# A decoder layer on one core: seven places reordered or cut finer, and cached values taken in pairs of batches

### What is the reference?

```python
h = rmsnorm(x, norm_mix_g);  z = h @ w_in          # z: gq gk gv gg glr dq dk dv
log_a = log_sigmoid(glr @ w_gk2 + b_gk) / 16
o_g = per token: S = diag(a) S + k^T v; o = q S    # 4 heads, 64-token blocks
o_g = rmsnorm(o_g, gla_norm_g) * silu(gg)
o_d = (softmax(q1 k1^T) - lam * softmax(q2 k2^T)) v   # 4 heads, q and k rms-normed
x = x + concat(o_g, rmsnorm(o_d) * (1 - lambda_init)) @ w_out
x = x + relu(rmsnorm(x) @ w_up)**2 @ w_down        # w_up 1024 x 4096
```

### What does the change do?

Eight edits stand in the diff.

1. `split_after`: raw piece 13 is split at group 28 and no longer at group 27.
2. At group 21 DVE does `gkq(21)` and the tick's side work before it splits piece 11 (it did both splits first); SP loads one raw piece less at group 22, and makes up for it at group 23.
3. `spread_r`: the small third product goes to bank 3 instead of bank 5 and waits no longer for ACT's copy of bank 5.
4. `feed_first` on SP: the load of up tile t + 3 and the store of the low part of t + 1 are issued after the two ticks of up tile x, not before them; those of the last up tile of a group after down tick 1.
5. The last output: the last three pieces, four 128-column blocks each, are cut into two pieces of two blocks, in other banks. The last part of the samples is stored from ACT's own queue.
6. `feed_last`, v = 7: high and low part of x2 are made before the tile of `split_high` and `split_low`.
7. `cached_values` on SP: eight pages (two units) are loaded in two steps of four, every fourth tick, after one wait for the pair before. The page numbers are read into registers in the two steps ahead of them (`ask`).
8. `cached_values` on PE: units u - 1 and u follow each other directly at s = 2u + 3 for odd u, so s = 5, 9, 13 to 65. The totals stay at s = 11 + 8b.

```diff
 
-    table = {1: [4], 2: [5], 9: [6], 11: [7], 12: [8, 9], 21: [10, 11], 24: [12], 27: [13],
+    table = {1: [4], 2: [5], 9: [6], 11: [7], 12: [8, 9], 21: [10, 11], 24: [12], 28: [13],
              32: [14, 15], 33: [16], 35: [17], 41: [18, 19], 43: [20], 45: [21], 50: [22, 23]}
     return table.get(g, [])
...
                 m["late"]["sync"](sp)
-            while r < 24 and r - RAW < 4 + len([x for y in range(g) for x in split_after(y)]):
+            while r < 24 and r - RAW < 4 + len([x for y in range(g) for x in split_after(y)]) - (g == START["gv"] - 2):
                 weights(r)
...
             pe.matmul(ps[:, 6, :], m["ones"][:, :], dg[:, HALF:SEQ], start=True, stop=True).then_inc(r_spread, 1)
-            pe.wait_ge(rb_made, 1)
-            pe.matmul(ps[:, 5, 0:NS], m["ones"][0:NS, :], dg[0:NS, SEQ:NT], start=True, stop=True).then_inc(r_spread, 1)
+            pe.wait_ge(xg_made, NTILE + 1)
+            pe.wait_ge(xt_copied, NTILE + 1)
+            pe.matmul(ps[:, 3, 0:NS], m["ones"][0:NS, :], dg[0:NS, SEQ:NT], start=True, stop=True).then_inc(r_spread, 1)
 
         def turn_heads(z):
...
                 pe.wait_ge(xg_made, NTILE + 1)
+                pe.wait_ge(rb_made, 2)
             for h in range(H):
                 ins = pe.transpose(ps[:, turn_bank(z), h * P:(h + 1) * P], st[:, z % 2, h * P:(h + 1) * P],
                                    m["ident"][:, :])
...
                 beside(TICK[g])
             for r in split_after(g):
-                split_low(r)
+                if r != 11:
+                    split_low(r)
             if units_first:
...
                 low_rank(g)
             elif kind in ("gk", "gq"):
                 gkq(g)
+                if 11 in split_after(g):
+                    split_low(11)
                 if x[1] == 2:
                     gkq_sample(g)
...
+        def next_up(t):
+            load_up(t + 3)
+            if KT + 2 <= t + 1 < KT + FT * KEPT_GROUPS:
+                keep_low(t + 1)
+
...
         tick = 2 * KT
         for g in range(FGROUPS):
             for x in range(FT):
-                t = KT + FT * g + x
-                load_up(t + 3)
-                if KT + 2 <= t + 1 < KT + FT * KEPT_GROUPS:
-                    keep_low(t + 1)
                 beside(tick)
                 beside(tick + 1)
                 tick += 2
+                if x + 1 < FT:
+                    next_up(KT + FT * g + x)
             for o in range(KT):
                 beside(tick)
                 tick += 1
+                if o == 1:
+                    next_up(KT + FT * g + FT - 1)
...
-    pieces = [(0, 0, KT), (1, 0, KT), (2, PAIRS, KT), (3, PAIRS, KT), (4, PAIRS, KT), (2, 0, PAIRS), (4, 0, PAIRS), (3, 0, PAIRS)]
-    BY_DVE = (3, 0, PAIRS)
+    pieces = [(0, 0, KT), (1, 0, KT), (2, PAIRS, KT), (3, PAIRS, KT), (4, PAIRS, KT),
+              (2, 0, 2), (4, 0, 2), (3, 0, 2), (2, 2, PAIRS), (4, 2, PAIRS), (3, 2, PAIRS)]
+    BY_DVE, BY_ACT = (3, 2, PAIRS), (4, 2, PAIRS)
...
-        return (0, 1, 2)[t - 2] if k0 else (3, 4, 5)[t - 2]
+        return (3, 4, 5)[t - 2] if k0 == 0 else (0, 1, 2)[t - 2]
...
-        return ps[0:n, b, :]
+        return ps[0:n, b, 0:(k1 - k0) * P]
...
+        t, k0, k1 = piece
+        rows = a["y_sample"] if t == 4 else a["y_prompt"][HALF + t * P:HALF + (t + 1) * P, :]
+        return rows[:, k0 * P:k1 * P]
 
     def sync(sp):
...
-        def store_y(i):
-
-            t, k0, k1 = piece = pieces[i]
-            sp.wait_ge(*copied(piece))
-            rows = a["y_sample"] if t == 4 else a["y_prompt"][HALF + t * P:HALF + (t + 1) * P, :]
-            sp.dma_start(rows[:, k0 * P:k1 * P], piece_rows(piece)).then_inc(sem(f"y_out{i % 2}"), 16)
+        def store_y():
+            for i, piece in enumerate(pieces):
+                if piece != BY_ACT:
+                    sp.wait_ge(*copied(piece))
+                    sp.dma_start(rows_out(piece), piece_rows(piece)).then_inc(sem(f"y_out{i % 2}"), 16)
 
...
+                for i in (2, 3, 4):
+                    pe.wait_ge(*copied(pieces[i]))
                 for k in (2, 3):
                     pe.wait_ge(added, added_no(LAST, "P3", k))
-                    for i in (5, 6, 7):
+                    for i in (8, 9, 10):
                         turn(pieces[i], [k])
...
                 m["copy_yA"](1)
-            split_high(act, v + 2)
+            if v < KT - 1:
+                split_high(act, v + 2)
             if v == 1:
                 m["copy_yA"](2)
                 m["copy_yA"](3)
             act.wait_ge(x2_made, out_no(v, 1) + 1)
             act.activation(x2h[:, v, ALL], xt[:, v, ALL], ACT.Copy, scale=gain[:, KT + v:KT + v + 1]).then_inc(x2_high, 1)
+            if v == KT - 1:
+                split_high(act, v + 2)
             if v >= 2:
                 act.wait_ge(sq_added, row_no(v - 2))
             act.activation(sqt[:, v % 2, ALL], xt[:, v, ALL], ACT.Square).then_inc(sq_made, 1)
...
             if piece != BY_DVE:
                 copy_y(piece)
+        act.wait_ge(*copied(BY_ACT))
+        act.dma_start(rows_out(BY_ACT), piece_rows(BY_ACT)).then_inc(sem(f"y_out{pieces.index(BY_ACT) % 2}"), 16)
...
                     .then_inc(x2_made, 1)
-            split_low(dve, v + 2)
+            if v < KT - 1:
+                split_low(dve, v + 2)
             dve.wait_ge(x2_high, KT + v + 1)
             dve.scalar_tensor_tensor(x2l[:, v, ALL], xt[:, v, ALL], gain[:, KT + v:KT + v + 1], x2h[:, v, ALL].bitcast(FP32),
                                      ALU.mult, ALU.subtract).then_inc(x2_low, 1)
+            if v == KT - 1:
+                split_low(dve, v + 2)
         for g in range(FGROUPS):
             if g == 0:
...
             sp.wait_ge(sem(f"od_out{i}"), (96, 80, 80)[i])
         sp.wait_ge(sem("st_updated"), 4)
+        asked = {}
+
+        def ask(u):
+            for v in range(4 * u, 4 * u + 4):
+                asked[v] = sp.value_load(m["pages"][0:1, v:v + 1], min_val=0, max_val=NPOOL - 1)
+
         for s in range(STEPS):
-            u, j = divmod(s, 2)
-            if u < VALUE_UNITS:
-                if j == 0 and u >= VRING:
-                    sp.wait_ge(v_used, u - VRING + 1)
-                for v in (4 * u + 2 * j, 4 * u + 2 * j + 1):
+            u, j = divmod(s, 4)
+            u = 2 * u + j - 2
+            if j >= 2 and u < VALUE_UNITS:
+                if u < VRING:
+                    ask(u)
+                if u >= VRING:
+                    sp.wait_ge(v_used, u - u % 2)
+                for v in range(4 * u, 4 * u + 4):
                     if v == 7:
                         sp.wait_ge(v_added, 1)
-                    page = sp.value_load(m["pages"][0:1, v:v + 1], min_val=0, max_val=NPOOL - 1)
-                    sp.dma_start(vring[v % 8][:, :], a["cache_v"][bass.ds(page, 1), :, :].rearrange("a p n -> p (a n)"))\
+                    sp.dma_start(vring[v % 8][:, :], a["cache_v"][bass.ds(asked[v], 1), :, :].rearrange("a p n -> p (a n)"))\
                         .then_inc(v_in[u % VRING], 16)
+            elif j < 2 and u + 2 >= VRING and u + 2 < VALUE_UNITS:
+                ask(u + 2)
             yield
 
     def gpsimd(pool):
...
 
+        def unit(u):
+            b, l = divmod(u, 4)
+            pe.wait_ge(v_in[u % VRING], keys_in[u % VRING] + 64 * (u // VRING + 1))
+            if u == 0:
+                pe.wait_ge(sem("exp_made"), 4)
+                pe.wait_ge(sem("coef_made"), 1)
+            if l == 0 and b >= 2:
+                pe.wait_ge(v_added, b)
+            for g in range(4):
+                ins = pe.matmul(ps[32 * g:32 * g + 32, 2 + b % 2, :], sd[:, b, 4 * l:4 * l + 4, :].rearrange("p g h -> p (g h)"),
+                                vring[(4 * u + g) % 8][:, :], start=l == 0, stop=l == 3, tile_position=(0, 32 * g))
+            ins.then_inc(v_used, 1)
+
         for s in range(STEPS):
             u, j = divmod(s - 3, 2)
-            if j == 0 and 0 <= u < VALUE_UNITS:
-                b, l = divmod(u, 4)
-                pe.wait_ge(v_in[u % VRING], keys_in[u % VRING] + 64 * (u // VRING + 1))
-                if u == 0:
-                    pe.wait_ge(sem("exp_made"), 4)
-                    pe.wait_ge(sem("coef_made"), 1)
-                if l == 0 and b >= 2:
-                    pe.wait_ge(v_added, b)
-                for g in range(4):
-                    ins = pe.matmul(ps[32 * g:32 * g + 32, 2 + b % 2, :], sd[:, b, 4 * l:4 * l + 4, :].rearrange("p g h -> p (g h)"),
-                                    vring[(4 * u + g) % 8][:, :], start=l == 0, stop=l == 3, tile_position=(0, 32 * g))
-                ins.then_inc(v_used, 1)
+            if j == 0 and u % 2 and 0 <= u < VALUE_UNITS:
+                unit(u - 1)
+                unit(u)
             b, j = divmod(s - 11, 8)
             if j == 0 and 0 <= b < NS:
                 total(b)
...
                 run("sync", sp)
-                for i in range(8):
-                    m["store_yB"](i)
+                m["store_yB"]()
```

(12 more changed lines are left out.)

### What does the profiler show before the change?

The page is one execution under the profiler, slowest core; times in us unless marked ns, Lnnn a source line. Parts: engine busy times, 40 slices in busy tenths (PEclk is TensorE's granted clock), DMA queues, the critical chain, the costliest instruction groups (busy, mean ns, idle before and its releaser), DMA issues.

```text
span 1359.4 us, 23930 instructions
## 1 busy us (share of the span) xinstructions
PE 1343.5 (99%) x8605; PEld 1121.7 (83%) x8605; DVE 894.5 (66%) x1619; ACT 577.5 (42%) x1075; POOL 393.1 (29%) x395
## 2 busy tenths in 40 slices
PE   9999999999999999999999999999999999999998
PEld 8778778777777777787766777667999999999998
DVE  6469667746748777767666664444466665877785
ACT  7563333415545654632424341232454454344532
POOL 3648424445524435251000000000332211332030
PEclk9999999999999999999999999999999999999999
DMA  9467734454256475776667675872555565133301
GB/s 325 124 187 224 225 124 164 139 163 134 86 178 203 153 258 156 230 227 207 223 220 263 180 237 170 296 265 94 194 194 181 173 229 171 47 109 109 109 33 64
DMA packets 125832, 240.35 MB, mean 177 GB/s; under 512 B 13633, under 2 KB 46690, under 8 KB 125714
## 3 DMA queue, kind: packets, MB, share of 16 engines
q1 hardware_dynamic: 116514, 214.69, 48.6%
q10 hardware_dynamic: 9200, 24.13, 5.5%
HBM read 198.16 MB, written 40.62 MB: 176 GB/s over the span
## 4 chain that ended last, share of the span: by engine, by line
PE 85%; DVE 6%; DMA 3%; ACT 2%; issue 2%; SPq 1%; POOL 1%; ACTq 0%; DVEq 0%; POOLq 0%
PE ps L87 23%; PE ps L89 22%; PE ps L88 22%; PE ps L1557 2%; PE ps L1376 2%; PE ps L1594 2%; PE ps L3378 2%; DVE sd L3128 1%; PE ps L1578 1%; DMA kr<-in_cache_k 1%; DVE wl L830 1%; POOL kr L3143 1%; PE ps L425 1%; PE ps L1418 1%; PE ps L1792 1%
## 5 line engine op out<-in xcount | busy, mean ns | idle before, releaser
L3143 POOL TENSOR_TENSOR kr<-kr,qb 128x512 f32<-128x512 f32 x128 | 173.1, 1361 | 167.2 <-DVE sd L3128 115.8
L87 PE MATMUL ps<-x2hB,uw_h 128*128 128x264 f32 (+1 forms) x512 | 145.2, 284 | 0.6 <-DVE x2lB L2927 0.6
L88 PE MATMUL ps<-x2lB,uw_h 128*128 128x264 f32 (+1 forms) x512 | 144.7, 283 | 0.0
L89 PE MATMUL ps<-x2hB,uw_l 128*128 128x264 f32 (+1 forms) x512 | 144.5, 282 | 0.0
L87 PE MATMUL ps<-part_h,fh 128*128 128x264 f32 (+1 forms) x448 | 127.8, 285 | 0.0
L89 PE MATMUL ps<-part_h,fl 128*128 128x264 f32 (+1 forms) x448 | 127.0, 284 | 0.0
L88 PE MATMUL ps<-part_l,fh 128*128 128x264 f32 (+1 forms) x448 | 126.9, 283 | 0.0
L2912 DVE TENSOR_TENSOR xt<-xt,ps 128x264 f32<-128x264 f32 (+1 forms) x224 | 87.2, 420 | 35.9 <-PE ps L89 35.7
L3128 DVE TENSOR_REDUCE sd<-kr 128x8 f32<-128x512 f32 x128 | 84.8, 675 | 33.2 <-POOL kr L3143 33.1
L87 PE MATMUL ps<-uh,dh 128*128 128x512 f32 x256 | 104.9, 410 | 0.8 <-DVE xt L2231 0.8
L87 PE MATMUL ps<-x2hA,uw_h 128*128 128x512 f32 x256 | 105.2, 411 | 0.0
(11 more groups left out here) (392 smaller groups left out, 3411.0 us busy)
## 6 DMA issues: line engine op xcount, KB each, us to landing
kr<-in_cache_k SPq DMA_DIRECT2D x128, 256.0 KB, 3.2
raw_up<-in_w_up_units SPq DMA_DIRECT2D x64, 512.0 KB, 4.3
vr<-in_cache_v SPq DMA_DIRECT2D x128, 256.0 KB, 3.6
raw_dn<-in_w_down SPq DMA_DIRECT2D x32, 512.0 KB, 6.1
raw_dn<-in_w_down ACTq DMA_DIRECT2D x32, 512.0 KB, 5.8
raw<-in_w_in_units SPq DMA_DIRECT2D x23, 512.0 KB, 5.9
raw_up<-in_w_out_units SPq DMA_DIRECT2D x16, 512.0 KB, 4.1
kept_up_low<-uw_l SPq DMA_DIRECT2D x14, 512.0 KB, 6.7
```

Of the source, the lines that this page charges most:

```text
L87: pe.matmul(out, lh, rh, start=first and n == 0, stop=False, skip_group_check=onto)
L88: pe.matmul(out, lh, rl, start=False, stop=False, skip_group_check=onto)
L89: ins = pe.matmul(out, ll, rh, start=False, stop=last and n == len(ks) - 1, skip_group_check=onto)
L3143: pool.tensor_tensor(k[:, :], k[:, :], qb[v // PAGES][:, :], ALU.mult).then_inc(k_multiplied, 1)
```

### How fast was the old version?

| | |
|---|---|
| median of three executions | 1359.09 us (1358.19 to 1359.66) |
| the profiled execution's own time | 1361.13 us |
| its span | 1359.4 us |
| PE busy (matmuls) | 1343.5 us, 99% |
| DVE, ACT, POOL busy | 894.5 us, 577.5 us, 393.1 us |
| mean DMA rate | 177 GB/s |

### What was expected?

PE was taken as the bound, busy 1343.5 of 1359.4 us. Terms -2.8 (pairs), -1.5 (pages), -0.6 (keys), -4.3 (front), -0.6 (x2) and -0.3 (end) sum to -10.1: 1359.09 - 10.1 = 1349.0 us, range 1345.9 to 1353.7.

### Faster or slower?

New time over old: 0.9942, so faster.

The changed kernel takes 1351.8 us (median of five executions, 1351.42 to 1353.16) against 1359.09 before: a ratio of 0.9942, 95% interval 0.9927 to 0.9956, or 7.9 us less by the ratio and 7.3 by the medians. The forecast was 1349.0 with a range to 1353.7. The profiled execution took 1353.09 with a span of 1351.4, so span against span the change is -8.0.

A forecast was written before the change was run, and what follows sets the result against it.

The forecast's parts named there:

- main case: Whole kernel: the terms hold about as summed, giving 1346 to 1351 us; chance 0.64.
- rival A: Front: clock dip stays or moves (+1.6), next recurrence link waits up to 1.7; 1350.7 to 1352.4 us; chance 0.16.
- -1.7, +0.2 and -1.6: Front at phase 6: PE's wait goes (-1.7), a new wait next tick (+0.2), the clock dip goes (-1.6).
- The reason given for the clock: After phase 6's wait: that wait and 32 small matmuls together feed the dip, which goes with the wait, -1.6 us.
- Front together: ... I take -4.3: Front, edits 1 to 3: terms sum to -5.2 us, taken as -4.3 since later waits can take gains back.
- part of the gain be taken there: Front, DVE's reading of group 22: it may not move earlier, so -1.0 of the 1.4 us wait was taken.
- I take the wait as gone, -1.5: Values: PE's wait for pages at L3378 goes, -1.5 us; bounds -1.5 and +4.
- eight pages then leave SP about 3.7 us after the pair before has been used: Value page loads on SP: at 0.45 us an issue, eight pages are issued within about 3.7 us.
- the 1 us to spare: Value pages: the last lands at 10.0 us if it takes 6.26 again; the next pair is due at 11.0.
- turns between SP's and ACT's loads: Value pages: engines alternating between queues would give ACT's down tiles up to half the rate, making the last page later.
- Rival C: Values: every pair waits for its pages and the kernel is slower, 1365.5 us by the rate bounds; chance 0.04.
- moved behind, the wait goes: x2 at v = 7: with DVE's split moved behind, PE's wait for x2's low part goes, -0.6 us.

The follow-up runs named there:

- e3: Kernel before with only piece 11 split after gkq(21), one raw load moved, and the small spread in bank 3: ratio 0.9993.
- e10: Kernel before with only up-tile loads after the ticks, page loads for pairs on SP and paired value units on PE: ratio 0.9967, -4.5 us.
- e5: Kernel before with only the value page numbers read one tick ahead into registers, units still one by one: ratio 1.0006.
- e11: Kernel before with only x2 made before the tile split at v = 7 and the last output cut into smaller pieces: ratio 0.9989.
- e4: Kernel before with only page loads for pairs on SP and paired value units on PE: ratio 1.0058, 7.9 us slower.
- e2: Changed kernel with raw piece 13 split at group 27 again: ratio to the kernel before 0.9961.
- e1: Kernel before with only raw piece 13 split at group 28: ratio 0.9978, -3.0 us.
- e6: Changed kernel with all eight pages of a pair issued in one step: ratio to the kernel before 0.9932.
- e8: Changed kernel with the norm's first step on DVE after two low factors in place of three: ratio to the kernel before 0.9937.
- e12: Changed kernel with three key steps moved into gv and dk, eight pages in one step, the norm one factor earlier: 1351.97 us, ratio to the kernel before 0.9931.
- e7: Changed kernel with 33 key steps in gk and gq in place of 36, the rest in later ticks: ratio to the kernel before 0.9946.
- e9: Changed kernel with up-tile loads on SP before the ticks again: ratio to the kernel before 1.0002.

### Why was the prediction right, and where it was not?

The measured 1351.8 lies in the forecast range, but outside the 1346 to 1351 of the main case and inside those of rival A. The sum was 2.1 us too good, and the parts below miss by 2.7 one way and 0.7 the other, so the closeness is in part luck. In part it is the draw of the profile it was made from, which has the slow stretch and the longest wait for pages of the traces with the old loads. The "7.9 in all" of the prediction is the sum of the six waits that it shows; the view has six more, 3.8 us together (the longest 1.6, for POOL's `ident`), which no edit touches.

**Pairs.** 2.07 for a pair and 0.53 for a total alone were forecast, 2.06 and 0.55 measured. Nine pairs whose even unit stood without a total save 1.19 x 2 - 2.05 = 0.33 each, the seven others nothing: 2.9 against 2.8.

**Edit 1.** -1.7, +0.2 and -1.6 were forecast, -1.7 and -1.5 measured, also by itself; the 0.2 did not come. The reason given for the clock was too simple. These are the kernels by their longest wait before phase 6 and the clock behind it: 1.70 (before), 1.64 (e3), 1.90 (e10) and 1.90 (e5) with a stretch at 0.5, of 3.4 us in the first and 6.8 in the others; 1.89 (e11), 1.18 (e4), 0.89 (e2) and none (those with edit 1) without. So four of the five traces with a wait of 1.64 to 1.90 have it. But e10 and e11 have the same code there and the same wait, and only one has the stretch. Windows of PE from phase 6 on in e10, and right behind it in e11:

```profile
166.30:172.70 6.40, 6.40 (x26) 0.50 0.84 265
```

```profile
168.50:170.30 1.80, 1.80 (x8) 1.00 1.00 275
```

That fits what the Trainium skill says ("TensorE: Matmul & The Clock Gate", "What's actually happening"): its gate looks at moments that do not depend on the kernel's start. No run here moves the moment and nothing else, so that it is the cause is argued. Every kernel with edit 1 is without the stretch at this place. From 160 to 172 us PE needs 0.9 us more without edit 1 in e2, 1.3 in e4, 2.0 in e11, 3.3 in the kernel before, and 4.8 to 5.1 in e3, e5 and e10. The mean is 3.2, against the 3.1 of the forecast; that the one profile lay so close to it is luck.

The mean clocks of all executions fit that. The mean clock of an execution is 0.999 or 1.000 in the traces without a slow stretch inside and 0.997 to 0.999 in those with one. 35 of 63 executions of the kernel before have 0.998 or less, and none of 29 of the changed kernel, e1, e6, e8 and e12. None of the ten of e2 has it either, though e2 is without edit 1. In e7 and e9, with edit 1, two of four and nine of ten have it, and their traces show the stretch at a later wait (307 and 743 us).

**Edits 2 and 3: the step that failed.** "Front together: ... I take -4.3" allowed 0.9 for gains taken back. Edits 2 and 3 were entered with -2.1 and kept 0.4 of it in this pair of traces (the table up to 138 us). The other traces tell the two edits apart. In the six with both edits and all 36 key steps (changed kernel, e2, e3, e6, e8, e9) PE gains 1.4 to 1.7 at group 21 and loses 1.1 to 2.0, on average 1.6, at group 22: edit 2 is worth nothing, not the 1.0 of its 1.4. The prediction named this wait ("part of the gain be taken there") and sized it at 0.4. Edit 3 gains 1.2 every time. The wait for the reading of group 20, by which the table takes 0.9 of it back, is no new one: it is there in e1, e4, e5 and e11 too, without edits 2 and 3, with 1.8, 0.7, 0.7 and 0.4. On average over the six and over the six traces of the old code (before, e1, e4, e5, e10, e11) the two edits together keep 1.0 of the 2.1. What paces group 22 is shown by e7: three products of POOL fewer, and the waits for `st` go; in e12 too. With 36 key steps of 1.25 us or more POOL has no slack in gk and gq, and DVE's readings stand behind its sums. What e7 and e12 add is that past this link stand others (waits for stores of v at 300 us, a split at 256), each with less slack than the 2.9 us gained. Rival A, at 0.16, had the gain taken back by a later link, but its other half, a clock dip that stays or moves, did not come: the front gave 3.8 in place of 4.3.

**Pages.** "I take the wait as gone, -1.5" was too sure of one profile. The loads unit by unit show 1.5, 0.7, 0.6, 1.1 and 0 us in five traces (before, e1, e3, e5, e11), the loads in pairs with edit 4 beside them show 0.9 once and 0 in six (e2, e6, e7, e8, e10, e12, two of them with eight pages in a step). The mean is about 0.8 before and 0.1 after: the term was about half as large as written. A single issue took 0.52 to 0.58 us, against 0.45 forecast and 0.90 before. But "eight pages then leave SP about 3.7 us after the pair before has been used" holds for eight in a row (3.8 in e6); edit 7 issues them in two steps a tick apart, so the last leaves 6.4 to 6.5 after, and the 1 us to spare is not there behind the recurrence's loads. On turns between SP's and ACT's loads the packets of the changed kernel's trace speak: from 735 to 737 us ACT's load of a down tile, issued at 732.07, moves 0.48 MB and SP's queue, whose page issued at 730.47 is still to land, 0.25 MB. Both queues are served at once; what that costs a page, no run measures.

**Edit 4: right in size, wrong in weight.** -0.6 forecast for the keys, -0.8 measured. But I looked only for what the new order puts behind SP's waits, and not for what the old order kept there: the loads of up tiles wait for DVE's split, and the pages of a pair, due in one burst, stood behind them. Rival C (slower) had the sign of e4. Its mechanism, the rate of the loads in every pair, was at most a part of it: by e9, 1.7 of the 2.9 us more of waiting came from a queue's order and 1.2 from slower landing, in one place and not in every pair. Without edit 4 the change is worth nothing (e9), and the pairs alone cost 7.9 (e4).

**Edit 6.** -0.6 forecast, 0 measured: 0.9 gained, 0.9 to 1.0 given back 9 us later. The step "moved behind, the wait goes" stopped at the next consumer of the split, and left out the norm, a chain from DVE over POOL (2.08 us) back to DVE, which did not start any earlier for it. Shown by e8, which starts it one factor sooner.

**The end.** -0.3 forecast, -0.7 measured. The three more stores on SP ran together (1347.26, three in 2.04 us) and the last samples' part left from ACT's queue.

The sum was -10.1 and the span moved by -8.0: +0.9 pages, +0.5 front, +0.6 edit 6 and +0.7 for the small new waits beside the values, less 0.2 for keys, 0.1 for pairs and 0.4 for the end.

### What carries over to other kernels?

When a queue is in order, look for each issue at the condition of the one ahead of it, not only at its own: an edit that looks like 0.6 us can be what a burst of loads needs to be there in time. A stall removed from a chain of jobs that share engines is worth only what the next link has in slack, so look for the next wait behind it before booking the gain; here edits 2 and 3 kept 1.0 of 2.1 us and the x2 edit none. And a wait of one profile is a draw: between four traces of the same code (before, e1, e3, e11) the same wait for pages was 0 to 1.5 us.

### What did the runs show of the hardware that was not expected?

With the same 1.9 us wait before the same 32 small matmuls, the granted clock was 0.50 for 6.8 us from within them on in one kernel (e10) and stayed at 1.00 in another (e11). Pages of 256 KB landed 4.6 us after their issue by the median of the changed kernel's page (3.6 in the kernel before), and 6.63 behind the recurrence's loads (its wait of 0.9); the chain of waits has that one as

```profile
730.47 6.63 DMA vr<-in_cache_v
```

where 2 us more than the median decide whether PE waits.
